# Moving a head's last divisions one block later in the next head's VectorE order

**Trace summary.** One profiled execution on the slowest core, in us unless ns is written; L12 is line 12 of the kernel. 1 busy time (PEld: TensorE's weight loads), 2 busy tenths in 40 slices (PEclk: granted clock), 3 DMA queues, 4 the chain that ended last, 5 costly groups with the idle time before them and its releaser, 6 DMA issues.

```text
span 2158.6 us, 30088 instructions
## 1 busy us (share of the span) xinstructions
PE 1972.4 (91%) x11813; PEld 1850.5 (86%) x11813; DVE 872.4 (40%) x1424; ACT 518.2 (24%) x852; POOL 553.4 (26%) x347
## 2 busy tenths in 40 slices
PE   5999999999899899366889999999999999999999
PEld 3777999998888888325879899999999999999899
DVE  3250135443555555212753242444244424442643
ACT  4421323333333333105322210001000100010611
POOL 2221211222122222212222332332233223321531
PEclk8999999998999999668989999999999999999999
DMA  5212532453333431377321121111111111120021
GB/s 164 75 40 83 151 111 91 130 156 112 92 80 97 111 84 50 117 251 258 110 79 39 58 60 39 39 49 48 39 39 49 48 39 39 50 68 24 28 83 44
DMA packets 182100, 179.22 MB, mean 83 GB/s; under 512 B 25642, under 2 KB 149614, under 8 KB 182018
## 3 DMA queue, kind: packets, MB, share of 16 engines
q1 hardware_dynamic: 163692, 156.00, 24.3%
q10 hardware_dynamic: 17302, 21.96, 2.9%
q0 software_dynamic: 1024, 0.13, 0.0%
HBM read 143.13 MB, written 34.94 MB: 82 GB/s over the span
## 4 chain that ended last, share of the span: by engine, by line
PE 74%; DVE 9%; issue 9%; ACT 5%; DMA 1%; POOL 1%; POOLq 1%; ACTq 0%; DVEq 0%; SPq 0%
PE pair L2035 24%; PE bank L2035 20%; PE bank L1797 11%; PE bank L1748 5%; PE pair L1929 3%; PE pair L1748 2%; DVE yb L1509 2%; DVE nb L1495 1%; ACT pth L1159 1%; ACT lg L1155 1%; DVE ptl L1500 1%; PE pair L1727 1%; DVE XR L1692 1%; PE pair L1809 1%; PE pair L1912 1%
## 5 line engine op out<-in xcount | busy, mean ns | idle before, releaser
L1797 PE MATMUL bank<-acth,fwh 128*128 128x352 f32 x768 | 265.3, 345 | 2.6 <-DVE nrow L1477 1.8
L1797 PE MATMUL bank<-actl,fwh 128*128 128x352 f32 x768 | 253.6, 330 | 0.0
L1797 PE MATMUL bank<-acth,fwl 128*128 128x352 f32 x768 | 253.6, 330 | 0.0
L2035 PE MATMUL bank<-acth,wha 128*128 128x352 f32 x640 | 211.6, 331 | 33.7 <-DVE actl L1578 18.9
L2035 PE MATMUL bank<-actl,wha 128*128 128x352 f32 x640 | 208.5, 326 | 0.0
L2035 PE MATMUL bank<-acth,wla 128*128 128x352 f32 x640 | 208.1, 325 | 0.0
L2035 PE MATMUL pair<-hh,whb 128*128 128x352 f32 x528 | 173.6, 329 | 25.0 <-DVE XR L1692 24.5
L813 POOL TENSOR_TENSOR fwl<-fraw,fwh 128x1024 fp32r<-128x1024 f32 x32 | 78.1, 2440 | 389.9 <-ACT fwh L1020 389.9
L919 POOL CAST wha<-raw 128x1024 fp32r<-128x1024 f32 x46 | 51.9, 1128 | 488.4 <-PE pair L2035 208.6
L2035 PE MATMUL pair<-hh,wlb 128*128 128x352 f32 x528 | 169.4, 321 | 0.0
L2035 PE MATMUL pair<-hl,whb 128*128 128x352 f32 x528 | 169.3, 321 | 0.0
(11 more groups left out here) (355 smaller groups left out, 4610.6 us busy)
## 6 DMA issues: line engine op xcount, KB each, us to landing
raw<-in_w_gu SPq DMA_DIRECT2D x44, 512.0 KB, 3.8
fraw<-in_w_in SPq DMA_DIRECT2D x32, 512.0 KB, 5.3
scratch_zT<-fout ACTq DMA_DIRECT2D x24, 528.0 KB, 4.2
raw<-in_w_down SPq DMA_DIRECT2D x22, 512.0 KB, 3.5
gs<-scratch_zT SPq DMA_DIRECT2D x16, 528.0 KB, 3.7
ktg<-in_cache_kT SPq DMA_DIRECT2D x32, 256.0 KB, 2.9
vpg<-in_cache_v SPq DMA_DIRECT2D x32, 256.0 KB, 2.9
wraw<-in_w_in SPq DMA_DIRECT2D x12, 512.0 KB, 5.1
```

The costliest lines, as they stand in the source:

```text
L1797: ins = nc.tensor.matmul(BANK[u % 2][:, 0:TW], w[j][:, k, :], x[:, k, cut(t)], start=m == 0, stop=m == 3 * KC - 1)
L2035: ins = nc.tensor.matmul(out, w[i](k), x[j](k), start=n == 0, stop=n == total - 1)
```

**Starting point.**

- median of 3 runs (lowest, highest): 2160.6 us (2159.22, 2162.84)
- the profiled execution's own time: 2160.39 us
- its span in the profile: 2158.6 us
- PE busy: 1972.4 us (91%)
- DVE busy: 872.4 us (40%)
- POOL busy: 553.4 us (26%)
- ACT busy: 518.2 us (24%)
- reciprocals of `out3` (L1509): 32, each 1758 to 1761 ns, starting from 548.0 to 886.3 us
- products of `out3` (L1510): 32, each 416 to 418 ns

**Computes.**

```python
f_cum = jnp.cumsum(lf, axis=1)
...
logits = jnp.einsum('bthd,bshd->bhts', qb, k).astype(jnp.float32) * F_SCALE
logits = logits + fb.transpose(0, 2, 1)[..., None] - f_keys[:, :, None, :]
logits = jnp.where(kpos[None, :] <= qpos[:, None], logits, -jnp.inf)
p = jax.nn.softmax(logits, axis=-1)
return jnp.einsum('bhts,bshd->bthd', p.astype(v.dtype), v)
```

**Modification.** Quarter 2 of the last head is divided behind `low3` of block 1 and ahead of `bias3` of block 3, instead of between `low3` of block 0 and `bias3` of block 2; quarter 3 behind `low3` of block 2, instead of that of block 1. Nothing else differs: the order of all `bias3` and `low3` is the same, as are the places of quarters 0 and 1.

```diff
             for g in range(HF):
                 own.step(nc.vector.tensor_copy(fcol[:].unsqueeze(2), col[:, 0:NCH, 32 + g:33 + g]))
-                bias3(g, 0)
-                if g:
-                    low3(g - 1, 7)
-                bias3(g, 1)
-                low3(g, 0)
-                if g:
-                    out3(g - 1, 2)
-                bias3(g, 2)
-                low3(g, 1)
-                if g:
-                    out3(g - 1, 3)
-                for i in range(3, NCH):
+                for i in range(NCH):
                     bias3(g, i)
-                    low3(g, i - 1)
+                    if i or g:
+                        low3(*((g, i - 1) if i else (g - 1, 7)))
+                    if g and i in (2, 3):
+                        out3(g - 1, i)
                     if i in (5, 6):
                         out3(g, i - 5)
             low3(HF - 1, 7)
```

**After the run.** Run time stayed within half a per cent, up by 0.29%.

The changed kernel takes 2164.67 us (median of 11 runs, 2162.53 to 2170.55) against 2159.22 us (11 runs, 2155.61 to 2162.84): ratio 1.0029, 95% interval 1.0019 to 1.0039, that is about 6.3 us slower (4.1 to 8.4); the two medians lie 5.45 us apart. In a second series the ratio was 1.0044 (1.0025 to 1.0062), about 9.5 us. The profiled execution took 2163.85 us.

The account below looks back on a forecast made before the run. It took a chain of waits between DVE, ACT and PE, about 45 us a head with no engine full, as the bound. Six heads at 1.0 us added about 6 us, giving 2166.5 us, 8 in 10 between 2159 and 2173.

Parts of the forecast that it names:

- nothing is gained by emptying the first place: DVE ahead of block 2's reduction: it could start about 0.45 us earlier, but GpSimd holds the small operation behind; gain nil.
- the middle place (between the low part of block 1 and the reduction of block 3) changes nothing: DVE between the low part of block 1 and block 3's reduction: a division lies there before and after, no change.
- the exponential of block 4 moves by 2.15 us: The division ahead of block 4's reduction takes 2.15 us on DVE, moving ACT's exponential from 632.54 to about 634.7.
- 1.2 us are absorbed behind that exponential and 1.0 us a head is left: Behind block 4's exponential, the next reduction waits for PE's filler matmuls until 635.89: about 1.2 us absorbed, 1.0 left per head.
- the last head has more gate work on PE and hides its share: In the last head, PE has more filler, which should hide the 1.0 us delay; only six heads pay.
- The sum: Over the whole kernel, six heads with 1.0 us left in each make about +6 us.
- The strongest way to the other side: Shifted waits change TensorE's clock at the last block's values; four more short heads give 2157.6 or 2155 us; faster: 0.15.

**Why the prediction came out right, and where its steps were off.**

The times below are counted, where they are said to be so far into the period, from the start of the last block's values of the head before; a period is the time from there to the same point one head on. For each block DVE does a reduction over its logits and a small bias operation, ACT takes the exponential, PE transposes it, and DVE's subtraction leaves the low part of the transpose.

The main cause: a division of 2.15 us was put on DVE between the low part of block 2 and the reduction of block 4, where DVE had no idle time and the next exponential waits for DVE. With a division added there and everything else as before, a head took 44.93 us instead of 43.44 and the kernel 1.0048 of its time; with the changed kernel's division moved behind that reduction and its bias operation, it took 43.43 us a head and 1.0001 of the time.

- **That nothing is gained by emptying the first place** (between the low part of block 0 and the reduction of block 2) was right. The reduction started 0.43 us earlier into the period, and the small bias operation behind it, 1.58 instead of 1.17 us long, ended 7.74 us into the period both times, with GpSimd's subtraction (712.14 and 712.12 us after, 713.63 and 713.61 before). Its inputs, the maximum and the forget column, both lie in SBUF, as do those of the subtraction. The Trainium skill, in "SBUF — State Buffer", section "Who interferes with whom", says: "A DVE instruction with two SBUF inputs contends with a GpSimd instruction that reads SBUF". The trace agrees: the same operation takes 0.22 us where GpSimd is idle, and 1.17 to 1.87 us behind a subtraction of 2.38 to 2.42 us. For block 6 it takes 1.85 to 1.87 us in heads 1 to 6 and 0.22 us in the last head, where GpSimd has no subtraction at that place. With that place empty and no division in the third, a head took 43.46 us, as before.
- **That the middle place (between the low part of block 1 and the reduction of block 3) changes nothing** was right: in both kernels one division lies there, and the reduction behind it starts 11.28 us into the period (717.17 - 705.89 and 715.68 - 704.40).
- **That the exponential of block 4 moves by 2.15 us** was right, if a little small: it was 2.24 us (17.22 against 14.98 us into the period).
- **That 1.2 us are absorbed behind that exponential and 1.0 us a head is left** was the right mechanism with the term mis-sized. It followed DVE only, to the reduction of block 5, and that did come only 0.81 us late (723.57 - 704.40 = 19.17 against 724.25 - 705.89 = 18.36). But PE's transposes of block 4 wait for the low part of block 3 as well, and those started 1.24 us late (19.39 against 18.15), after a wait of 1.10 us. What PE does from there, the values of blocks 2 and 3 and two half units of the gate projection, sets the start of block 6's logits (25.24 against 23.98 us into the period), so PE's delay is the one that lasts. 0.95 us is absorbed and 1.30 us left: with half a division in the same place 0.96 was absorbed and 0.40 left.
- **That the last head has more gate work on PE and hides its share** was wrong. From its predecessor's last values to its own it took 40.48 us before (839.09 to 879.57) and 41.81 after (839.98 to 881.79): 1.33 us, as in the others. It has no more gate work than heads 1 to 6: two half units behind each of blocks 4 to 7, as they have.
- **The sum.** Six heads at 1.0 us made 6; the periods say 6 x 1.30 + 1.33 = 9.1 us, so the two steps above left out 3.1 us. That the measured 6.3 us (4.1 to 8.4) lies so near to the forecast is luck. In the first profiled pair TensorE's clock gave most of the loss back (six against one of eight heads at the lower clock, about 1.5 us each: 1.78 us more in the stretch instead of 9.1); in a second pair (four against three) the stretch took 6.87 us more. A second series of runs lost about 9.5 us (5.4 to 13.4), about what the periods say. The mean granted clock of the changed kernel's runs was 0.9553 in the first series and 0.9538 in the second, where the kernel before had 0.9537. So a higher clock would fit the smaller loss of the first series, but it didn't come again; that the longer schedule favours it is not shown.
- **The strongest way to the other side**, that more heads get the higher clock at the last block's values and the kernel comes out faster, went in the direction named in the first profiled pair and was too small to turn the result. The lowest of 11 runs was 2162.53 us after, 2155.61 before.

The later store of the output, which also delays the transfers queued behind it, costs nothing that shows: with the division and the store about 1 us later still (store issued 17.22 us into the period, 16.21 in the changed kernel, 11.37 before), the time was that of before.

**What to carry to other kernels.**

Before work is moved to another place on an engine's queue, write down for both places how long the engine is idle there and who waits for the operation behind. Here the freed 2.15 us on DVE lay ahead of an operation that another engine held anyway, and the new place had no idle time at all, while 1.37 us of idle time lay one operation further on. Follow a delay along every consumer, not only back to the same engine: what DVE made up, PE had already lost. And compare stretches at the same granted clock before the times of two executions.

**What was not expected of the hardware.**

The last block's values, 24 matmuls, take 3.05 us at a granted clock of 1.00 (the 2.4 GHz level) in some heads of one execution, and 4.3 to 4.6 us in others, at a mean of 0.62 over the 4.55 us from 616.06, so mostly at the 1.2 GHz level. Ahead of them PE does much the same in both: in the kernel before it was busy 1.88 of the 4.0 us from 612.0, with the lower clock after, and 1.91 of the 4.0 us from 701.8, with the full clock after. So about 1.5 us a head come and go between executions of one kernel.

DVE's reciprocal of a 64 x 256 tile takes 1.76 us and of a 64 x 128 tile 0.96 us, against 0.42 and 0.28 us for the product of the same tiles: 0.80 us for 128 columns, 6.2 ns a column.
